# One exponential over two score banks for two attention steps

### Which function is being tuned?

```python
h = rmsnorm(x, norm_mix_g[l])
proj = h @ w_in[l]                       # q, k, v of both branches and two gates, 4352 columns
# per-head RMS norm of q and k, then
ya = dilated_mixer(qa, ka, va, biases_a)  # 8 heads, windows (128, 1), (512, 4), (2048, 16)
yb = banded_attention(qb, kb, vb, bias_b, 128, 128, sink=sink_b[l])   # 8 query heads, 2 key heads
merged = sigmoid(ga) * (ya @ w_branch_a[l]) + sigmoid(gb) * (yb @ w_branch_b[l])
x = x + merged @ w_out[l]
h = rmsnorm(x, norm_ffn_g[l])
x = x + (silu(h @ w_ffn_gate[l]) * (h @ w_ffn_up[l])) @ w_ffn_down[l]
h = rmsnorm(x, norm_ple_g[l])
x = x + sigmoid(h @ w_ple_gate[l]) * (p[l] @ w_ple_proj[l])

# inside both attentions, per block of queries and its band of keys:
s = q @ k.T * hd ** -0.5 + bias          # masked outside the window
pr = exp(s) / (sum(exp(s)) [+ exp(sink)])
o = pr @ v
```

### What was edited?

Two of the eight PSUM banks become one tensor of 1024 columns, and `run_steps` goes through the steps two by two. The score products of both steps are emitted first, then one exponential over 1024 columns, then the product on VectorE, and then the first step's fill, the sums of an older step, the second step's fill and the sums of the next older step. The sums follow two pairs of steps later, as `look` is now 2 pairs where it was 4 steps. The three pairs of tiles that hold the exponentials stay.

```diff
--- before.py
+++ after.py
@@ -228,7 +228,9 @@
         vecs = sb("vecs_s", [128, 2 * NVL], F32)
         vd = sb("vd", [128, 2 * NVL], F32)
         tabf = sb("tabf", [33, 16], F32)
-        psb = [stack.enter_context(nc.psum_tensor(f"ps{i}", [128, 512], F32)) for i in range(8)]
+        spair = stack.enter_context(nc.psum_tensor("ps01", [128, 1024], F32))
+        psb = [spair[:, 0:512], spair[:, 512:1024]]
+        psb += [stack.enter_context(nc.psum_tensor(f"ps{i}", [128, 512], F32)) for i in range(2, 8)]
 
         S = Sched(nc, stack)
         ones_b = cst_b[:, 0:128]
@@ -634,59 +636,59 @@
             while late:
                 late.popleft()[1]()
 
-        SB, OB = (0, 1), (2, 3)
+        OB = (2, 3)
 
         def run_steps(steps, fill, look):
-            n = len(steps)
+            n = len(steps) // 2
+            assert n * 2 == len(steps)
             slots = {}
+
+            def sums(st, ps):
+                g = st["group"]
+                if "bank" not in g:
+                    g["bank"] = rot("O", OB)
+                ob_ = g["bank"]
+                pvs = st["pv"]
+                for j, (lhsT, c0, c1, oap, rd) in enumerate(pvs):
+                    first = not g.get("started")
+                    g["started"] = True
+                    S.op("pe", lambda e, lhsT=lhsT, c0=c0, c1=c1, oap=oap, first=first, last=(st["last"] and j == len(pvs) - 1): e.matmul(
+                        oap(psb[ob_][:, :]), lhsT=lhsT, rhs=P[ps][:, c0:c1], start=first, stop=last, skip_group_check=True),
+                        reads=[("P", ps)] + rd, writes=[("ps", ob_)], inc=(j == len(pvs) - 1))
+                if st["last"]:
+                    g["post"](ob_)
+
             for i in range(n + look):
-                if i < n:
-                    st = steps[i]
+                two = steps[2 * i:2 * i + 2] if i < n else []
+                for x, st in enumerate(two):
                     if st.get("pre"):
                         st["pre"]()
-                    bk = rot("S", SB)
-                    if i % 2 == 0:
-                        pj = rot("P", range(3))
-                    ps = 2 * pj + i % 2
-                    slots[i] = ps
                     q = st["qk"]
                     for j, (lhsT, rhs, c0, c1, rd) in enumerate(q):
-                        S.op("pe", lambda e, lhsT=lhsT, rhs=rhs, c0=c0, c1=c1: e.matmul(
-                            psb[bk][:, c0:c1], lhsT=lhsT, rhs=rhs, start=True, stop=True),
-                            reads=rd, writes=[("ps", bk)], inc=(j == len(q) - 1))
-                    S.op("act", lambda e: e.activation(out=P[ps][:, :], in_=psb[bk][:, :], func=AF.Exp),
-                         reads=[("ps", bk)], writes=[("P", ps)])
-                    if i % 2 == 1:
-                        o0, dims = steps[i - 1]["ev"]
-                        o1, dims1 = st["ev"]
-                        assert dims == dims1 and steps[i - 1]["e"] == st["e"]
-                        ev = ap(Ebuf[:, :, :], o0, [[o1 - o0, 2]] + dims)
-                        pv = PP[pj].rearrange("p (g a b) -> p g a b", g=2, a=dims[0][1])
-                        S.op("dve", lambda e: e.tensor_tensor(out=pv, in0=pv, in1=ev, op=ALU.mult),
-                             reads=[("P", ps - 1), ("P", ps), ("E", st["e"])], writes=[("P", ps - 1), ("P", ps)])
-                    now[0] = i
-                    if late and late[0][0] <= i:
-                        late.popleft()[1]()
-                    fill.run(st["fill"])
-                if i >= look:
-                    st = steps[i - look]
-                    ps = slots[i - look]
-                    g = st["group"]
-                    if "bank" not in g:
-                        g["bank"] = rot("O", OB)
-                        if g.get("init"):
-                            g["init"](g["bank"])
-                            g["started"] = True
-                    ob_ = g["bank"]
-                    pvs = st["pv"]
-                    for j, (lhsT, c0, c1, oap, rd) in enumerate(pvs):
-                        first = not g.get("started")
-                        g["started"] = True
-                        S.op("pe", lambda e, lhsT=lhsT, c0=c0, c1=c1, oap=oap, first=first, last=(st["last"] and j == len(pvs) - 1): e.matmul(
-                            oap(psb[ob_][:, :]), lhsT=lhsT, rhs=P[ps][:, c0:c1], start=first, stop=last, skip_group_check=True),
-                            reads=[("P", ps)] + rd, writes=[("ps", ob_)], inc=(j == len(pvs) - 1))
-                    if st["last"]:
-                        g["post"](ob_)
+                        S.op("pe", lambda e, lhsT=lhsT, rhs=rhs, c0=c0, c1=c1, x=x: e.matmul(
+                            psb[x][:, c0:c1], lhsT=lhsT, rhs=rhs, start=True, stop=True),
+                            reads=rd, writes=[("ps", x)], inc=(j == len(q) - 1))
+                if two:
+                    pj = rot("P", range(3))
+                    slots[i] = pj
+                    keys = [("P", 2 * pj), ("P", 2 * pj + 1)]
+                    S.op("act", lambda e: e.activation(out=PP[pj], in_=spair[:, :], func=AF.Exp),
+                         reads=[("ps", 0), ("ps", 1)], writes=keys)
+                    o0, dims = two[0]["ev"]
+                    o1, dims1 = two[1]["ev"]
+                    assert dims == dims1 and two[0]["e"] == two[1]["e"]
+                    ev = ap(Ebuf[:, :, :], o0, [[o1 - o0, 2]] + dims)
+                    pv = PP[pj].rearrange("p (g a b) -> p g a b", g=2, a=dims[0][1])
+                    S.op("dve", lambda e: e.tensor_tensor(out=pv, in0=pv, in1=ev, op=ALU.mult),
+                         reads=keys + [("E", two[0]["e"])], writes=keys)
+                for x in range(2):
+                    now[0] = 2 * i + x
+                    if two:
+                        if late and late[0][0] <= now[0]:
+                            late.popleft()[1]()
+                        fill.run(two[x]["fill"])
+                    if i >= look:
+                        sums(steps[2 * (i - look) + x], 2 * slots[i - look] + x)
             late_flush()
 
         def e_rep(h, off, width, rep):
@@ -1187,7 +1189,7 @@
                     fill.add(segs[c])
                 ps_[0]["pre"] = pre
                 steps += ps_
-            run_steps(steps, fill, 4)
+            run_steps(steps, fill, 2)
             fill.drain()
 
 
@@ -1233,7 +1235,7 @@
                 fill.drain()
                 fill.add(merge0)
             bs[first8]["pre"] = start_merge
-            run_steps(bs, fill, look)
+            run_steps(bs, fill, 2)
             fill.drain()
             S.alias(R_X(2), K_X2)
             load_x(src_x, 2, skey(2))
```

### Where does the old version spend its time?

The page is one execution under the profiler, slowest core; times in us unless marked ns, Lnnn a source line. Parts: engine busy times, 40 slices in busy tenths (PEclk is TensorE's granted clock), DMA queues, the critical chain, the costliest instruction groups (busy, mean ns, idle before and its releaser), DMA issues.

```text
span 2241.3 us, 32719 instructions; the slowest of 8 cores (2232.8 to 2241.3 us)
## 1 busy us (share of the span) xinstructions
PE 2081.4 (93%) x11296; PEld 1023.9 (46%) x11296; DVE 1126.8 (50%) x1647; ACT 947.0 (42%) x1527; POOL 186.7 (8%) x201
## 2 busy tenths in 40 slices
PE   5888879899999999999989887898999999999998
PEld 1555534344444444444446564343444444444443
DVE  3677877555421221125855787765654112211376
ACT  4688886544311001113656888854523110011232
POOL 4110000000110000000130100000000100010000
PEclk9999999999999999999999999999999999999999
DMA  8752432474644203531253524253535721062113
GB/s 230 134 69 48 74 57 45 69 132 57 94 57 62 38 1 47 71 39 29 83 127 86 67 56 80 32 94 57 113 49 83 96 34 26 1 89 29 30 34 135
DMA packets 240187, 154.43 MB, mean 69 GB/s; under 512 B 88795, under 2 KB 217979, under 8 KB 239995
## 3 DMA queue, kind: packets, MB, share of 16 engines
q0 software_dynamic: 152240, 85.01, 29.1%
q1 hardware_dynamic: 87788, 67.33, 10.3%
HBM read 211.07 MB, written 21.00 MB: 104 GB/s over the span
## 4 chain that ended last, share of the span: by engine, by line
PE 83%; ACT 7%; issue 4%; DVE 4%; DMA 2%; ACTq 0%; DVEq 0%; POOL 0%; SPq 0%; POOLq 0%
PE ps L116 67%; PE ps L113 15%; ACT YP L113 2%; DVE X L113 2%; ACT G L113 2%; ACT scr L113 2%; DMA ring<-w_in 1%; DVE YP L113 1%; DVE hT L113 1%; ACT sq L113 1%; ACT hT L113 0%; ACT L113 0%; DMA X<-kst 0%; DVE scr L113 0%; ACTq L90 0%
## 5 line engine op out<-in xcount | busy, mean ns | idle before, releaser
L116 PE MATMUL ps<-hT,ring 128*128 128x512 bf16 x4536 | 1116.9, 382 | 13.6 <-DMA ring<-w_in 8.1
L116 PEld LDWEIGHTS ps<-hT,ring 128*128 128x128 bf16 x4536 | 443.1, 99 | 509.1 <-issue 28.3
L113 ACT ACTIVATE scr<-ps 128x512 f32<-128x512 f32 x480 | 274.7, 596 | 894.4 <-PE ps L113 871.7
L113 ACT ACTIVATE YP<-ps 128x512 bf16<-128x512 f32 x504 | 291.6, 592 | 158.5 <-PE ps L113 148.9
L113 DVE TENSOR_TENSOR G<-ps,scr 128x512 bf16<-128x512 f32 x176 | 113.4, 686 | 465.3 <-PE ps L113 465.3
L116 PE MATMUL ps<-G,YP 128*128 128x512 bf16 x1280 | 297.2, 379 | 0.0
L113 DVE TENSOR_TENSOR X<-ps,X 128x512 f32<-128x512 f32 x192 | 131.1, 688 | 177.8 <-PE ps L113 177.6
L113 PE MATMUL ps<-hT,ring 128*128 128x512 bf16 x648 | 218.2, 381 | 0.1
L113 DVE TENSOR_TENSOR YP<-YP,Ebuf 128x1024 bf16<-128x1024 bf16 x252 | 173.1, 688 | 84.3 <-ACT YP L113 83.3
L116 PEld LDWEIGHTS ps<-G,YP 128*128 128x128 bf16 x1280 | 125.3, 98 | 151.0
L113 PE MATMUL ps<-YP,G 128*128 128x512 bf16 (+2 forms) x536 | 159.5, 301 | 6.3 <-DVE X L113 3.5
(11 more groups left out here) (82 smaller groups left out, 1813.6 us busy)
## 6 DMA issues: line engine op xcount, KB each, us to landing
ring<-w_in POOLq DMA_DIRECT2D x42, 512.0 KB, 8.1
X<-x SPq DMA_DIRECT2D x16, 1024.0 KB, 13.8
YP<-w_ffn_down POOLq DMA_DIRECT2D x8, 1408.0 KB, 18.5
ring<-w_ffn_gate POOLq DMA_DIRECT2D x20, 512.0 KB, 6.2
ring<-w_ffn_up POOLq DMA_DIRECT2D x20, 512.0 KB, 7.9
ring<-w_out POOLq DMA_DIRECT2D x8, 1024.0 KB, 9.6
xscr<-X SPq DMA_DIRECT2D x8, 1024.0 KB, 4.2
X<-xscr SPq DMA_DIRECT2D x8, 1024.0 KB, 8.6
```

The costliest lines, as they stand in the source:

```text
L113: self.prog[eng].append(lambda e, c=call, s=s: getattr(e, c[0])(*c[1], **c[2]).then_inc(s, 1))
L116: self.prog[eng].append(lambda e, c=call: getattr(e, c[0])(*c[1], **c[2]))
```

### How long did it take before?

| what | before |
|---|---|
| time, median of 3 runs | 2250.89 us (2245.7 to 2593.16) |
| the profiled execution's own time | 2242.86 us |
| its span, the slowest core | 2241.3 us (all cores 2232.8 to 2241.3) |
| TensorE busy | 2081.4 us, 93% |
| VectorE busy | 1126.8 us, 50% |
| ScalarE busy | 947.0 us, 42% |
| chain of work that ended last | TensorE 83%, ScalarE 7%, issue 4%, VectorE 4%, DMA 2% |

### What was predicted before the run?

The prediction took TensorE as the longest engine in attention, not full, with ScalarE close behind. From 2251 us it took off 17 us of waits and added 8 us for the tighter loop: 2242 us, range 2215 to 2272.

### What happened to the run time?

Run time went up by 0.56%.

The changed kernel is slower: 2260.76 us (median of 6 runs) against 2249.43 us for the kernel before, a ratio of 1.0056 with a 95% interval of 1.004 to 1.0071, some 12.6 us. (The medians are over all runs; the ratios leave out runs in which one die was disturbed.) The profiled execution spans 2258.5 us on the slowest core, 2246.6 to 2258.5 us on all eight.

A forecast was written before the change was run, and what follows sets the result against it.

The forecast's parts named there:

- the size of the loss: Attention: two score banks freed together make the next score products wait 0.5 us on 16 of 252 pairs, 8 us back.
- the gain of ScalarE: Attention: 504 exponentials become 252, each saving a start of about 156 ns, so ScalarE gains 39 us, little on the path.
- half of the wait, 17 us: Attention, both layers: of some 34 us that TensorE waited for exponentials, half was counted as won, 17 us.
- TensorE sets the end in attention: Two attention stretches, about 82 to 500 and 1190 to 1580 us: TensorE longest but not full, ScalarE close behind.
- nothing outside attention depends on the change: Outside the attention stretches, about 82 to 500 and 1190 to 1580 us, nothing was to change.
- lost double buffering: Attention: half of the pairs wait 0.5 us, 63 us less the 17, about 2297 us; slower by over 2% had chance 0.12.

### Why was the prediction wrong?

**The direction.** A gain of 9 us was forecast, inside a range of 2215 to 2272 us; measured was a loss of 0.5 to 0.6% (2260.76 us against 2249.43, 1.0056; 1.0049 in a second session). The time lies in the range, which was wide enough for either sign; the sign is wrong.

**The main cause is that both score banks are freed together.** The score products of the next pair of steps cannot start in either bank before the whole exponential has ended. With the new order of emission and two exponentials of 512 columns that free their banks one by one, the kernel took 2242.71 us, 0.9993 of the kernel before. With the same instructions and one wait more, so that the first product of a pair waits for both exponentials, it took 2252.83 us, 1.0039 of before, and TensorE's waits for exponentials rose on one core from 27.3 to 46.5 us. That is 10 us of the 11 to 13 us lost. On the slowest core the wide exponential in place of the two adds 0.1% more, within the measurement. Averaged over all eight cores the joint wait adds 6.8 us (2237.9 to 2244.7) and the wide exponential another 4.7 us (to 2249.4): the release is the larger part in both counts, and the wide instruction, from which the gain was to come, brings none in either.

**What failed first: the size of the loss.** The prediction named the joint release and gave it half a microsecond on 16 of 252 pairs, 8 us, on the ground that fill and sums cover the wait mostly. The joint wait alone brought 19.2 us of waits on one core and some 10 us of time, against two exponentials that free their banks one by one. The mean of the waits before (9.0 us in 17) was a poor measure for it, because those waits were seen with banks freed one by one. The new wait is the rest of ScalarE's queue plus a whole 1.02 us, and where the fill has run out it repeats at the next pair: at one such place TensorE stood still for 1.56 us and then for 0.87 us, with ScalarE idle 0.91 us in between.

**What failed second: the gain of ScalarE.** The prediction took 156 ns per start from two rows (592 ns for 512 columns, 1901 ns for 2048) and 39 us in all. One long exponential did take 1017 ns, near the estimate of 1030, but the two short ones that it replaces take 1.06 to 1.09 us when they follow each other. With the release held the same, ScalarE's busy time fell by 13.0 us only (940.6 to 927.6), or 52 ns per pair; 6.4 us had come before that with the new order, which puts two exponentials back to back (947.0 to 940.6). The profile's mean of one instruction runs from its start to its end; what a merged instruction saves is counted by the distance between two starts. The Trainium skill, in "ScalarE: Activation LUTs", section "What ACT_TABLE_LOAD costs", says that back-to-back activations overlap by about 93 ns; the trace comes near it, with 2 x 590 ns minus 1.07 us, or 110 ns.

**What failed third: half of the wait, 17 us, as gain.** The prediction counted half of the 34 us that TensorE waited for exponentials as won, and gave no ground for the half. With the joint release the waits are 46.5 us with two short exponentials and 46.2 us with the wide one (second session, one core; 46.2 and 44.7 us averaged over all cores), so the wide instruction bought 0.3 to 1.5 us. The end of such a wait is set by when the last column is done, and that hardly moved: 1.06 to 1.09 us after the start with two exponentials, 1.00 to 1.02 us with one.

**What held.** TensorE sets the end in attention, ScalarE is close behind it only in some stretches, and nothing outside attention depends on the change: in the profiled executions the changed kernel is behind by 6.0 us at the first gate product of the first feed-forward and by 6.3 us at the last, and by 15.0 and 15.1 us in the second layer (means of the eight cores). The rival on the other side, lost double buffering, was the right one; half of the pairs at 0.5 us (2297 us) was too much for it. The waits counted over the run rose by 12 us on the core compared, about 0.05 us for each of the 252 pairs, since only 45 waits were seen at all: the other pairs have enough between to cover them.

**What stays open.** The new order alone lowered the waits for exponentials by 6 us (33.2 to 27.3 us on one core) and gained no time that can be measured (0.9982 to 1.0003). In the profiled executions, on the six cores whose matmuls were all recorded, TensorE idled 155.7 us where it had idled 161.0 us before, and was busy 2081.6 us where it had been busy 2076.4 us (means, with the ends of matmuls modelled by the profile), with the same 11296 matmuls; why these took longer was not found. And the wide exponential goes with a lower granted clock of TensorE (as a share of the full 2.4 GHz): averaged over all cores of the runs that the ratios use it is 0.9842 (0.9825 in the first session), against 0.9862 with two exponentials and the joint wait, 0.9866 with separate release and 0.9867 before. Averaged in the same way, the spans of the cores are 2249.4, 2244.7, 2237.9 and 2238.6 us, so an average core loses 4.7 us to the wide exponential, while the slowest core shows hardly any of it. On the six cores TensorE's idle time is the same to 0.7 us (166.0 and 166.7 us) and its busy time rises from 2077.9 to 2083.2 us, and 0.2% of clock would give about 4.7 us. That the clock is the reason is not shown by this: cores with a clock of 0.987 or 0.988 took 2241.9 us on average with two exponentials and the joint wait (17 cores) and 2247.2 us with the wide one (7 cores). Why the clock is lower with the wide instruction was not tried.

### What carries over to other kernels?

Two PSUM banks in rotation are worth their rotation: merging the two reads into one instruction saves its start and takes the rotation away, so one would expect it to pay only with a second pair of banks, or where the writing engine surely has more other work between than the whole merged read takes plus the queue before it (neither was tried here). The Trainium skill, in "Perfetto Trace Analysis", section "Matmuls", advises the rotation: independent matmul groups should rotate through different banks so that the evacuation of one overlaps the next group's matmuls. This case agrees: the two kernels that differ only in the release are 10 us apart. And what a merge saves on an engine is to be read from the distance of two starts in the timeline, not from the mean duration of one instruction.

### What was not expected of the hardware?

Two activations of 512 columns from two PSUM banks, back to back, took 1.06 to 1.09 us together, and one of 1024 columns over both banks 1.00 to 1.02 us: of the second start some 0.05 us is left to see. And a wait of the same length does not always bring the clock down: after a wait of 3.35 us for VectorE near the end of the second attention, the kernel before kept full clock (2.4 GHz) on core 0 from 1588 us on, while the changed kernel had 0.58 in the 4 us from 1600 us on, so most of them at 1.2 GHz, after a wait of 3.36 us at the same place (rows before and after: the window, busy us and count of TensorE, its weight loads, VectorE, ScalarE and GpSimd, then the granted clock, the DMA share and GB/s):

```profile
1588.00:1592.00 4.00, 4.00 (x19) 1.83 (x20) 3.45 (x5) 2.16 (x2) 1.58 (x3) 1.00 0.63 189
```

```profile
1600.00:1604.00 4.00, 3.52 (x10) 1.31 (x11) 2.25 (x5) 1.91 (x1) 0.00 (x0) 0.58 0.55 158
```
